# All products of weights in a hybrid decoder step as single fp32 matmuls instead of three fp32r passes, with a weight ring of eight whole units

## The chip, the cores and the metric

The kernel runs on one core of a Trainium2 chip. The metric is the device time of one execution in microseconds (us). A core has a matrix engine (TensorE, "PE" in the rows, its weight loads "PEld"), three engines for elementwise work (VectorE "DVE", ScalarE "ACT", GpSimd "POOL"), a queue engine (SyncE "SP") that here only issues DMAs, and 16 DMA engines. "fp32r" is the type of an fp32 operand that TensorE reads at reduced precision; the kernel before builds fp32 precision from it by splitting each operand into a high part of that type and the rest.

## The reference, cut to what matters

One layer over 1024 prompt tokens and 8 decoding samples (1032 columns in all), width 1024, all in fp32:

```python
x = x + 0.5 * ((silu(h @ w_gate) * (h @ w_up)) @ w_down)    # h = rmsnorm(x), D_FF 2816
proj = rmsnorm(x) @ w_in                                    # 1024 -> 2048: q, k, v, u
o_sb = stick_breaking(q, k, v, paged caches)                # samples: 8192 past keys and values each
o_ssm = s5(u), with gelu(y) * sigmoid(gelu(y) @ w_glu + b)  # 512 x 512
mk, mv = rmsnorm(mem) @ w_xk, rmsnorm(mem) @ w_xv           # 256 memory tokens
x = x + concat(rmsnorm(o_sb), rmsnorm(o_ssm)) @ w_out
x = x + cross_attend(rmsnorm(x) @ w_xq, mk, mv) @ w_xo
x = x + 0.5 * (second FFN like the first)
y = rmsnorm(x, g_final)
```

Outputs are y, the new keys and values, the SSM states and the memory's keys and values.

## The kernel before, in words

The program is a row of phases with a barrier between them (`build`, at the end): `samples_ahead`, `ffn1`, `project_in`, `attention`, `ssm`, `memory`, `mix`, `cross_queries`, `cross`, `add_product("xo")`, `ffn_by_seven("ffn2")`. Activations stand transposed in SBUF, `[128 partitions, 8 blocks, tokens]`, so a product is `matmul(bank, 128x128 piece of the weight, 128 x N columns of the operand)` summed over the blocks.

**Splitting.** `Stream` (from L44) holds the weights: SP loads a unit (128 x 1024 fp32, 512 KB) into a ring `raw` of two slots; ACT copies it to `whi`, type fp32r (L89); DVE computes `wlo = raw - whi` (L98); `whi` and `wlo` have three slots each. Activations are split alike: by ACT and DVE in `Late.hi`/`Late.lo` (L146, L151), in `samples_ahead` (`a_hhi` L1273, `a_hlo` L1493), in `ffn1` (`ffn_ghi` L1745, `ffn_glo` L1792), in `cross` (L3424, L3472), and in `ffn_by_seven` (L2093, L2189, L2194, L2117, L2275, L2126, L2288). `three_passes` is then every product of a weight:

```python
    pe.matmul(out, whi, rhi, start=first, stop=False)          # L121
    pe.matmul(out, whi, rlo, start=False, stop=False)          # L122
    return pe.matmul(out, wlo, rhi, start=False, stop=last)    # L123
```

**ffn1.** Tiles of 512 tokens; 11 groups of 256 hidden columns. The order is written out by `Timetable` in 132 ticks, 12 per group. In each tick TensorE does 8 products of 512 columns: ticks 0 to 7 of a group are gate and up units, 8 to 11 the down product. Beside it the samples' attention over the paged caches runs: DVE scores 7 samples x 32 chunks of keys (a multiplication L636 and a reduction L641 for each), TensorE weighs the values of 6 samples in 96 quads (L737; fp32 operands as they are, four 32-column strips side by side), about one quad a tick from tick 24 on. `ROOM` is how the chunks are dealt over the ticks of a group. Rings: keys `KR` = 4 chunks, values `VR` = 8 pages. DVE also multiplies silu and up (L1787), adds the down product into x (L1808), and splits (L98, L1792), all in one order.

**Other products.** `Project` serves `in` (16 units x 2 tiles of 512), `glu` (4 units x 3 tiles of 344, 4 blocks), `m` (16 units x 256 columns), `mix`, `xq`, `xo` (8 units x 3 tiles of 344 each). `ffn_by_seven` takes 1032 columns in 11 groups; gate and up are a Strassen-Winograd scheme of seven half-size products: per group 14 products of 2 x 4 matmuls with 258 columns, with sums of weights made on DVE (L2206, L2210), combinations of results on DVE (L2226), then 48 down matmuls with 344 columns, whose results DVE adds to x (L2282).

**Products of unsplit fp32 operands that both kernels have:** in `cross`, the scores (L3493: `mkT` x `qT`, 128x128 weight, 256 columns, 8 rounds of 8 matmuls) and the weighted values (L3524: `mv` x `pT`, 128x128 weight, 512 columns, 8 rounds of 4 matmuls, both loops in the code shown below).

Of the kernel before, what the change touches and what calls it, by code (L numbers as in the profile page):

```python
# [33 lines left out]
RAW_RING = 2  # L34
W_RING = 3
# [8 lines left out]
class Stream:  # L44


    def __init__(self, k, name, width=D, more=()):
        self.k, self.width = k, width
        self.slots = [k.raw[:, r] for r in range(RAW_RING)] + list(more)
        self.ring = len(self.slots)  # L50
        self.begun = name in k.landed_ahead
        self.name, self.split_ahead, self.first = name, k.SPLIT_AHEAD.get(name, 0), k.FIRST_SLOT.get(name, 0)
        self.landed = list(k.landed_ahead[name]) if self.begun else []
        self.landed += [k.sem(f"{name}_landed{r}") for r in range(len(self.landed), self.ring)]
        self.hi_done = k.sem(f"{name}_hi_done")
        self.lo_done = k.sem(f"{name}_lo_done")

    def slot(self, n, c):
        return n % self.ring if isinstance(n, int) else c % RAW_RING

    def credits_dve(self, dve):
        dve.sem_inc(self.lo_done, self.ring)

    def load(self, eng, n, c, src, shape=None):
        if self.begun and isinstance(n, int) and n < RAW_RING:
            return
        eng.wait_ge(self.lo_done, n + 1)
        s = self.slot(n, c)
        dst = self.slots[s][:, 0:self.width]
        if shape:  # L70
            dst = dst.rearrange("p (k m) -> p k m", k=shape)
        eng.dma_start(dst, src).then_inc(self.landed[s], 16)

    def next_stage(self, sp, count, stage):

        for n in range(RAW_RING):
            sp.wait_ge(self.lo_done, count + n + 1 + (self.ring - RAW_RING))
            self.k.load_ahead(sp, stage, n)

    def hi(self, act, n, c, turn, free=None, used=None):  # L80
        if isinstance(n, int) and n < self.split_ahead:
            act.wait_ge(self.k.hi_ahead[self.name], n + 1)
            act.sem_inc(self.hi_done, 1)
            return
        s = self.slot(n, c)
        act.wait_ge(self.landed[s], 16 * (n // self.ring + 1 if isinstance(n, int) else turn))
        if free is not None:
            act.wait_ge(free, used)
        act.activation(self.k.whi[(c + self.first) % W_RING][:, 0:self.width], self.slots[s][:, 0:self.width], ACT.Copy).then_inc(self.hi_done, 1)  # L89

    def lo(self, dve, n, c):
        dve.wait_ge(self.hi_done, n + 1)
        if isinstance(n, int) and n < self.split_ahead:
            dve.wait_ge(self.k.lo_ahead[self.name], n + 1)
            dve.sem_inc(self.lo_done, 1)  # L95
            return
        s = (c + self.first) % W_RING
        dve.tensor_tensor(self.k.wlo[s][:, 0:self.width], self.slots[self.slot(n, c)][:, 0:self.width],  # L98
                          self.k.whi[s][:, 0:self.width].bitcast(F32), ALU.subtract).then_inc(self.lo_done, 1)

    def ready(self, pe, n):
        pe.wait_ge(self.lo_done, n + 1 + self.ring)


def each_unit(eng, count, body):

    full = count // 6
    if full > 1:
        with eng.Fori(0, full) as i:
            for c in range(6):  # L110
                body(i * 6 + c, c, i * 3 + (c // 2 + 1))
# [233 lines left out]
class Project:  # L345
# [31 lines left out]
    def act(self, act, drain=None, ahead=True, beside=None):  # L377
# [16 lines left out]
        if ahead:  # L394
            self.act_ahead(act)
# [3206 lines left out]
```

## Time and profile before

| | us |
|---|---|
| median of three runs | 2798.66 (2787.14 to 2803.94) |
| span of the profiled execution, first to last instruction | 2784.2 |
| PE busy | 2595.4 (93%) |
| DVE busy | 2030.1 (73%) |
| ACT busy | 850.8 (31%) |
| DMA queues q1, q0 | 36.4% and 14.7% of 16 engines |

The execution that was profiled has no time of its own beside its span; the three runs lie 3 to 20 us above that span, the median 14.5. The page's PE time is a union of pipelined instructions whose ends are modelled: two matmuls that start 0.16 us apart show 0.32 us each. The pace is read from starts.

### The profile page before, as it was taken

What the parts mean: (1) busy time and instruction counts of PE and PEld (TensorE: products, weight loads), DVE (VectorE), ACT (ScalarE), POOL (GpSimd) and SP (SyncE); (2) the same over time, 40 slices, a digit from 0 to 9 for tenths busy, and PEclk for the clock granted to TensorE, in tenths of its full rate; (3) what the DMA queues carried; (4) which work ended last, traced back from release to release, by engine and by line L of the source; (5) the groups of instructions that cost most, each with busy time, mean ns of one, the idle gap of its engine ahead of it and who ended that gap; (6) DMA issues with size and microseconds to landing.
All of it is one profiled execution on the core that took longest, in us unless ns stands there. A gap on an engine that the chain in (4) does not pass through costs nothing. (4 is left out here: it accounts for less than half of the span.)

```text
span 2784.2 us, 46173 instructions
## 1 busy us (share of the span) xinstructions
PE 2595.4 (93%) x15819; PEld 2109.1 (76%) x15819; DVE 2030.1 (73%) x2952; ACT 850.8 (31%) x1540; POOL 317.7 (11%) x580
## 2 busy tenths in 40 slices
PE   6789899999999999998879889898979999999998
PEld 4457666666666667885555689885979999999998
DVE  6659999899998966687874472636477777777777
ACT  4331112111122124007962550423242222222225
POOL 1010032323223220220012000010000000000000
PEclk8889999999999999999999899999989999999999
DMA  9976599999899972552439641126111211111111
GB/s 356 339 259 203 175 335 329 331 307 327 305 330 332 321 237 105 152 155 42 156 134 330 227 135 46 46 99 238 42 31 47 59 47 45 45 45 45 57 49 77
DMA packets 347974, 483.07 MB, mean 174 GB/s; under 512 B 31848, under 2 KB 229349, under 8 KB 345870
## 3 DMA queue, kind: packets, MB, share of 16 engines
q1 hardware_dynamic: 304886, 338.15, 36.4%
q0 software_dynamic: 42496, 142.33, 14.7%
q8 instruction: 95, 1.56, 0.2%
q14 instruction: 89, 0.73, 0.1%
q10 hardware_dynamic: 408, 0.31, 0.0%
HBM read 455.97 MB, written 24.72 MB: 173 GB/s over the span
## 5 line engine op out<-in xcount | busy, mean ns | idle before, releaser
L121 PE MATMUL banks<-ffn_ghi,whi 128*128 128x344 f32 (+1 forms) x880 | 317.8, 361 | 19.1 <-DVE xT L2282 10.6
L89 ACT ACTIVATE whi<-raw 128x1024 fp32r<-128x1024 f32 (+1 forms) x114 | 117.4, 1040 | 670.0 <-PE banks L123 583.7
L123 PE MATMUL banks<-ffn_ghi,wlo 128*128 128x344 f32 (+1 forms) x880 | 310.2, 352 | 0.0
L122 PE MATMUL banks<-ffn_glo,whi 128*128 128x344 f32 (+1 forms) x880 | 309.4, 352 | 0.0
L121 PE MATMUL banks<-a_hhi,whi 128*128 128x512 f32 x704 | 287.3, 408 | 4.2 <-DVEq L95 3.4
L636 DVE TENSOR_TENSOR ffn_kt<-ffn_kt,ffn_q 128x1024 f32<-128x1024 f32 x224 | 272.5, 1216 | 25.6 <-DMA ffn_kt<-in_cache_k_dram 25.6
L623 POOL DMA_DIRECT2D ffn_vt<-in_cache_v_dram x384 | 206.0, 537 | 649.4 <-issue 643.7
L123 PE MATMUL banks<-a_hhi,wlo 128*128 128x512 f32 x704 | 278.1, 395 | 0.0
L122 PE MATMUL banks<-a_hlo,whi 128*128 128x512 f32 x704 | 277.8, 395 | 0.0
L641 DVE TENSOR_REDUCE ffn_z<-ffn_kt 128x16 f32<-128x1024 f32 x224 | 272.6, 1217 | 5.7
L121 PEld LDWEIGHTS banks<-ffn_ghi,whi 128*128 128x128 f32 x880 | 166.4, 189 | 66.1 <-issue 23.7
L121 PE MATMUL banks<-ffn_t_hi,whi 128*128 128x258 f32 x704 | 199.7, 284 | 1.8 <-DVE wlo L2189 1.0
L123 PE MATMUL banks<-ffn_t_hi,wlo 128*128 128x258 f32 x704 | 199.5, 283 | 0.0
L122 PE MATMUL banks<-ffn_t_lo,whi 128*128 128x258 f32 x704 | 199.5, 283 | 0.0
L121 PEld LDWEIGHTS banks<-a_hhi,whi 128*128 128x128 f32 x704 | 132.6, 188 | 79.9 <-issue 36.7
L98 DVE TENSOR_TENSOR wlo<-raw,whi 128x1024 fp32r<-128x1024 f32 (+1 forms) x114 | 137.1, 1204 | 67.7 <-ACT whi L89 67.6
L123 PEld LDWEIGHTS banks<-ffn_ghi,wlo 128*128 128x128 f32 x880 | 166.4, 189 | 15.9
L122 PEld LDWEIGHTS banks<-ffn_glo,whi 128*128 128x128 f32 x880 | 166.7, 189 | 15.2 <-issue 1.2
L2093 ACT ACTIVATE whi<-raw 128x512 fp32r<-128x512 f32 x132 | 80.5, 624 | 313.2 <-PE banks L123 129.2
L121 PE MATMUL banks<-ffn_b_hi,whi 128*128 128x258 f32 x528 | 151.8, 288 | 7.3 <-DVE ffn_g L2226 7.3
L123 PEld LDWEIGHTS banks<-a_hhi,wlo 128*128 128x128 f32 x704 | 132.6, 188 | 31.1
L122 PEld LDWEIGHTS banks<-a_hlo,whi 128*128 128x128 f32 x704 | 132.7, 189 | 30.0 <-issue 1.9
(508 smaller groups left out, 5857.2 us busy)
## 6 DMA issues: line engine op xcount, KB each, us to landing
ffn_kt<-in_cache_k_dram SPq DMA_DIRECT2D x448, 256.0 KB, 4.4
ffn_vt<-in_cache_v_dram POOLq DMA_DIRECT2D x384, 256.0 KB, 5.1
raw<-in_w_ffn_gate_dram SPq DMA_DIRECT2D x44, 512.0 KB, 5.0
raw<-in_w_ffn_up_dram SPq DMA_DIRECT2D x44, 512.0 KB, 5.1
raw<-in_w_ffn_down_dram SPq DMA_DIRECT2D x44, 512.0 KB, 4.8
last_kt<-in_cache_k_dram POOLq DMA_DIRECT2D x64, 256.0 KB, 3.1
s_vt<-in_cache_v_dram SPq DMA_DIRECT2D x64, 256.0 KB, 6.3
s_vt<-in_cache_v_dram POOLq DMA_DIRECT2D x64, 256.0 KB, 5.8
```

The lines of the kernel that those rows point to most:

```text
L89: act.activation(self.k.whi[(c + self.first) % W_RING][:, 0:self.width], self.slots[s][:, 0:self.width], ACT.Copy).then_inc(self.hi_done, 1)
L98: dve.tensor_tensor(self.k.wlo[s][:, 0:self.width], self.slots[self.slot(n, c)][:, 0:self.width], self.k.whi[s][:, 0:self.width].bitcast(F ...
L121: pe.matmul(out, whi, rhi, start=first, stop=False)
L122: pe.matmul(out, whi, rlo, start=False, stop=False)
L123: return pe.matmul(out, wlo, rhi, start=False, stop=last)
L623: pool.dma_start(self.vt[:, n % self.VR], self.values[:, ds(page, 1), :]).then_inc(self.v_in[n % self.VR], 16)
L636: v.tensor_tensor(keys, keys, q, ALU.mult).then_inc(self.k_times_q, 1)
L641: v.tensor_reduce(self.z[:, c * 16:(c + 1) * 16], self.kt[:, r].rearrange("p (h d) -> p h d", d=64), AX.X, ALU.add).then_inc(self.scored, 1)
L2093: act.activation(half_slot(self.whi, 7 * ph + o), SOURCE[o], ACT.Copy).then_inc(w_hi, 1)
```

## The change

`three_passes`, `whi`, `wlo` and all instructions that split are gone. Each product is one `pe.matmul` on fp32 operands as they are. `raw` is a ring of eight whole units in the place of two raw and six half results; SP waits on the PE's count of the unit that used the slot. The key ring is 8 chunks and the value ring 16 pages; `ROOM` is dealt anew. The activations' operands are made by one scaling instruction each, by ACT and DVE in turn (`Late`). In `ssm` the whole `w_glu` comes in one 1 MB DMA. In `ffn_by_seven` gate, up and down units have slots of their own (pairs 0, 1, 2 of the ring), the four sums of weights of a half stand in a buffer of their own, and the seven operands are all made in the phase before (`seven_ahead`). Some buffers move.

```diff
-RAW_RING = 2
-W_RING = 3
+RING = 8
...
     def ready(self, pe, n):
-        pe.wait_ge(self.lo_done, n + 1 + self.ring)
+        pe.wait_ge(self.landed[n % RING], 16 * (n // RING + 1))
...
     def load(self, eng, n, src, parts, until=None):
+        if n < self.ahead:
             return
+        if n >= RING:
+            sem, value = until or (self.used, (n - RING + 1) * self.per_unit)
+            eng.wait_ge(sem, value)
+        eng.dma_start(self.slot(n).rearrange("p (k m) -> p k m", k=parts), src).then_inc(self.landed[n % RING], 16)
...
-    def hi(self, act, m):
+    def scale_by_act(self, act, m):
...
-    def lo(self, v, m):
+    def scale_by_dve(self, v, m):
         t, k, t0, n = self.at(m)
+        v.tensor_scalar(self.operand_[:, k, t0:t0 + n], self.src(k, t0, n), self.gain(k), None, ALU.mult).then_inc(self.by_dve, 1)
...
-    ROOM = (26, 22, 19, 29, 26, 29, 19, 29, 12, 19, 19, 19)
+    ROOM = (52, 45, 45, 52, 52, 45, 45, 52, 25, 25, 25, 25)
...
-    KR = 4
-    VR = 8
+    KR = 8
+    VR = 16
```

In `ffn1`, TensorE's units (the down tiles alike):

```diff
-                        last = three_passes(pe, ps[bank], self.whi[n % 3][:, k * P:(k + 1) * P],
-                                            self.wlo[n % 3][:, k * P:(k + 1) * P], hhi[:, k, t * 512:(t + 1) * 512],
-                                            hlo[:, k, t * 512:(t + 1) * 512], k == 0, k == KD - 1)
+                        last = pe.matmul(ps[bank], w.slot(n)[:, k * P:(k + 1) * P], h[:, k, t * 512:(t + 1) * 512],
+                                         start=k == 0, stop=k == KD - 1)
```

In `ffn1`, VectorE's ticks:

```diff
...
-                        w.lo(v, n, n % 6)
...
-                        g_lo_tile(i, 0, at - 2)
-                        g_lo_tile(i, 1, at - 6)
```

In `samples_ahead`, ScalarE:

```diff
-                for m in range(KD):
-                    hi(m)
...
-                for m in range(KD, 2 * KD):
-                    hi(m)
...
-                self.hi_of_next(act, "ffn", 0)
```

In `ssm`, SP:

```diff
-                glu.sp(sp)
-                glu.w.next_stage(sp, 4, "m")
+                sp.dma_start(glu_w[:, :, :], a["w_glu"].rearrange("(k p) n -> p k n", p=P)).then_inc(q["glu_in"], 16)
+                sp.wait_ge(late_v.v_used, 16 * Values.COUNT)
+                for n in range(len(self.first_units["m"])):
+                    self.load_ahead(sp, "m", n, self.M_SLOT + n)
```

In `ffn_by_seven`, SP:

```diff
+                    if not is_first(i):
+                        sp.wait_ge(product_ps, i * OPS)
+                    pair(1, lambda f: gate_unit(up, i, f), KD)
+                    if not is_first(i):
+                        sp.wait_ge(down_ps, i * TILES_DOWN)
+                    pair(2, lambda f: down_unit(i, f), 1)
                     if not last:
+                        sp.wait_ge(product_ps, i * OPS + 7)
+                        pair(0, lambda f: gate_unit(gate, i + 1, f), KD)
```

VectorE there makes all four sums of a half at once:

```diff
+                    v.tensor_tensor(s1[ph], a21[ph], a22[ph], ALU.add).then_inc(s_sum, 1)
+                    v.tensor_tensor(s3[ph], a11[ph], a21[ph], ALU.subtract).then_inc(s_sum, 1)
+                    v.tensor_tensor(s2[ph], s1[ph], a11[ph], ALU.subtract).then_inc(s_sum, 1)
+                    v.tensor_tensor(s4[ph], a12[ph], s2[ph], ALU.subtract).then_inc(s_sum, 1)
```

and TensorE's seven products:

```diff
-                    for k in range(KH):
-                        for q in range(2):
-                            last = three_passes(pe, out[:, q], whi[:, k * P:(k + 1) * P], wlo[:, k * P:(k + 1) * P],
+                    for q in range(2):
+                        for k in range(KH):
+                            last = pe.matmul(out[:, q], w[:, k * P:(k + 1) * P], operand[j][:, k, q * S:(q + 1) * S],
+                                             start=k == 0, stop=k == KH - 1)
```

## Rows read from the trace of the kernel before

**Rows 1.** The page, busy time of each engine, share of the span, instructions.
```profile
PE 2595.4 (93%) x15819; PEld 2109.1 (76%) x15819; DVE 2030.1 (73%) x2952; ACT 850.8 (31%) x1540; POOL 317.7 (11%) x580
```

**Rows 2.** Stages: window, length, busy us (x instructions) of each engine, granted clock, DMA share, GB/s.
```profile
173.40:1077.00 903.60, 886.96 (x4012) 619.92 (x4012) 792.02 (x874) 169.17 (x213) 212.37 (x394) 0.99 0.83 283
...
1265.00:1445.00 180.00, 150.91 (x1317) 103.11 (x1316) 135.94 (x144) 154.66 (x363) 13.00 (x22) 0.98 0.31 88
...
2100.00:2766.00 666.00, 655.45 (x4910) 649.05 (x4909) 489.26 (x823) 179.88 (x305) 0.00 (x0) 1.00 0.15 46
```

**Rows 3.** PE starts in ffn1 (start, duration): passes of 512 columns around a quad.
```profile
623.58 0.40 PE L123 MATMUL banks<-a_hhi,wlo 128*128 128x512 f32 x1
623.90 1.07 PE L737 MATMUL banks<-ffn_vt,ffn_w 128*32 128x512 f32 x8
...
625.24 0.39 PE L122 MATMUL banks<-a_hlo,whi 128*128 128x512 f32 x1
...
630.35 0.40 PE L123 MATMUL banks<-a_hhi,wlo 128*128 128x512 f32 x1
630.68 1.07 PE L737 MATMUL banks<-ffn_vt,ffn_w 128*32 128x512 f32 x8
```

**Rows 4.** PE starts in ffn2 and memory: passes of 258, 344 and 256 columns.
```profile
2269.88 0.29 PE L122 MATMUL banks<-ffn_b_lo,whi 128*128 128x258 f32 x1
...
2288.53 0.32 PE L121 MATMUL banks<-ffn_ghi,whi 128*128 128x344 f32 x1
...
2294.05 0.32 PE L123 MATMUL banks<-ffn_ghi,wlo 128*128 128x344 f32 x1
...
1609.05 0.28 PE L121 MATMUL banks<-m_hhi,whi 128*128 128x256 f32 x1
...
1611.88 0.28 PE L121 MATMUL banks<-m_hhi,whi 128*128 128x256 f32 x1
```

**Rows 5.** PE in the cross phase, one round of fp32 products on unsplit operands.
```profile
1874.97 3.60 PE L3524 MATMUL banks<-c_pT,mv 128*128 128x512 f32 x8
1878.41 3.62 PE L3493 MATMUL banks<-mkT,x_qT 128*128 128x256 f32 x16
1881.86 1.04 PE L3508 MATMUL banks<-ident,c_p 128*128 128x128 f32 x8
```

**Rows 6.** The lines L3524 and L3493 over the whole trace: count, duration min/median/max.
```profile
L3524 PE MATMUL banks<-c_pT,mv x64: 592/592/1062, 1867.2 to 1927.0; 128*128 128x512 f32 x64
L3493 PEld LDWEIGHTS banks<-mkT,x_qT x128: 189/190/192, 1852.1 to 1905.6; 128*128 128x128 f32 x128
L3493 PE MATMUL banks<-mkT,x_qT x128: 378/379/383, 1852.2 to 1905.8; 128*128 128x256 f32 x128
```

**Rows 7.** DVE groups, 200 to 335 us: line, forms, count, busy, mean ns, idle before.
```profile
L641 DVE TENSOR_REDUCE ffn_z<-ffn_kt 128x16 f32<-128x1024 f32 x39 | 47.4, 1217 | 1.0
L1808 DVE SCALAR_TENSOR_TENSOR xT<-banks,xT 128x512 f32<-128x512 f32 x28 | 18.2, 678 | 0.0
L98 DVE TENSOR_TENSOR wlo<-raw,whi 128x1024 fp32r<-128x1024 f32 x9 | 10.9, 1216 | 0.0
```

**Rows 8.** DVE starts in ffn1: a chunk and the split of a weight unit.
```profile
207.00 1.22 DVE L636 TENSOR_TENSOR ffn_kt<-ffn_kt,ffn_q 128x1024 f32<-128x1024 f32 x1
...
209.39 1.21 DVE L98 TENSOR_TENSOR wlo<-raw,whi 128x1024 fp32r<-128x1024 f32 x1
210.52 1.22 DVE L636 TENSOR_TENSOR ffn_kt<-ffn_kt,ffn_q 128x1024 f32<-128x1024 f32 x1
```

**Rows 9.** Chain that ended last: the split before the down product, two successive groups of ffn2.
```profile
2540.59 0.77 DVE wlo L2194
...
2605.18 0.77 DVE wlo L2194
```

**Rows 10.** PE, before and after splits at stage edges [idle before, releaser].
```profile
161.29 0.76 PE L1622 MATMUL banks<-a_ac,a_sel 128*8 128x512 f32 x1 [5.10 <-ACT a_ac L1287]
...
173.47 0.50 PE L121 MATMUL banks<-a_hhi,whi 128*128 128x512 f32 x1 [3.39 <-DVEq L95]
...
1563.46 0.63 PE L121 MATMUL banks<-s_ghi,whi 128*128 128x344 f32 x1 [3.78 <-DVE s_glo L3007]
...
2039.73 0.92 PE L121 MATMUL banks<-ffn_b_hi,whi 128*128 128x258 f32 x1
```

More of the change, by code:

```diff
@@ L44 @@
 class Stream:
[L47 to L65, printed above, removed]
-            return
[L67 to L99, printed above, removed]
@@ L101, in ready, with __init__ @@
-    def ready(self, pe, n):
-        pe.wait_ge(self.lo_done, n + 1 + self.ring)
[L105 to L111, printed above, removed]
-    elif full:
-        for c in range(6):
-            body(c, c, c // 2 + 1)
-    for n in range(full * 6, count):
-        body(n, n % 6, n // 2 + 1)
-def three_passes(pe, out, whi, wlo, rhi, rlo, first, last):
-    pe.matmul(out, whi, rhi, start=first, stop=False)
-    pe.matmul(out, whi, rlo, start=False, stop=False)
-    return pe.matmul(out, wlo, rhi, start=False, stop=last)
+    def __init__(self, k, name, used, per_unit, first=0):
+        self.k, self.used, self.per_unit, self.first = k, used, per_unit, first
+        ahead = k.landed_ahead.get(name, ())
+        self.ahead = len(ahead)
+        self.landed = list(ahead) + [k.sem(f"{name}_landed{r}") for r in range(self.ahead, RING)]
@@ L125, with __init__ @@
 class Late:
-    def __init__(self, k, name, tiles, src, gain, hi, lo, square=None, acc=None, root=None, mean=None, banks=(), blocks=KD,
+    def __init__(self, k, name, tiles, src, gain, operand, square=None, acc=None, root=None, mean=None, banks=(), blocks=KD,
                  first=1):
@@ L379, in act @@
         T = len(self.tiles)
-        def hi(n, c, turn):
-            self.w.hi(act, n, c, turn, self.summed, n * T + T)
-        def step(n, c, turn):
-            self.half = turn - 1
+        if ahead and self.late and not self.prepared:
+            for m in range(0, self.late.count(), 2):
+                self.late.scale_by_act(act, m)
+            if self.late.has_root:
+                for t in range(T):
+                    self.late.squares(act, t)
+                for t in range(T):
+                    self.late.roots(act, t)
@@ L433, in dve @@
     def dve(self, v, drain=None, ahead=True, beside=None):
         T = len(self.tiles)
-        def step(n, c, turn):
+        if ahead and self.late and not self.prepared:
+            for m in range(1, self.late.count(), 2):
+                self.late.scale_by_dve(v, m)
+            if self.late.has_root:
+                for t in range(T):
+                    self.late.adds(v, t)
+        for n in range(self.count):
             if drain:
@@ new lines, in body @@
+                def body(i, last):
+                    if is_first(i):
+                        mean_of(0)
+                        mean_of(1)
+                    copy_first(i, 0)
+                    if is_first(i):
+                        mean_of(2)
+                        for t, (t0, n) in enumerate(tiles):
+                            act.wait_ge(late.averaged, t + 1)
+                            act.activation(root[:, t0:t0 + n], mean[:, t, 0:n], ACT.Abs_reciprocal_sqrt).then_inc(late.rooted, 1)
+                    for n in range(4):
+                        silu_of(i, n)
+                    copy_first(i, 1)
+                    if last:
@@ L2311, in _ @@
[L2311 to L2327 removed]
+                weight_sums(0, 0)
```

768 lines of the change are left out of this document (229 added, 539 removed).

## The prediction

> **What bounds the kernel now.** I read the busy times first, then the stages, then the starts of single matmuls. TensorE is busy for 93% of the span, VectorE for 73%, ScalarE for 31% [rows 1]. By stages, TensorE fills 887 of 904 us of ffn1 and 655 of 666 us of the second FFN; VectorE fills 792 and 489 [rows 2]. So TensorE is the bound of the stages with weight products, with one qualification: busy time hides waits shorter than a matmul's latency, so the pace has to be read from starts.
>
> A pass of 512 columns starts 0.2323 us after the one before it (from 625.24 to 630.35, 22 intervals) [rows 3], one of 258 columns after 0.1203 us (from 2269.88 to 2288.53, 155 intervals), one of 344 after 0.1577 us (35 intervals to 2294.05), one of 256 after 0.118 us (24 intervals from 1609.05) [rows 4]. Three passes make a product: 0.697, 0.361, 0.473 and 0.354 us.
>
> **What one fp32 product costs.** The old kernel has such products in its cross phase. The code issues 4 x 8 = 32 matmuls at L3524 and 8 x 8 = 64 at L3493; the trace has 64 and 128 [rows 6]: each fp32 matmul runs as two records, each with its own weight load. A round of 8 records with 512 columns takes from 1874.97 to 1878.41, 0.430 us each; a round of 16 with 256 columns takes 3.45 us to 1881.86, 0.2156 us each [rows 5]. A product is therefore 0.859 us at 512 columns and 0.431 at 256. The line through both (0.000835 us per column and record) gives 0.578 us at 344 and 0.435 at 258; no row shows these two dense, and I bound them by the neighbours, 0.431 below and 0.859 above, taking the line because both its ends are dense runs of the same form. The change of a product is
>
> - 512 columns: 0.859 - 0.697 = +0.162 us
> - 344: 0.578 - 0.473 = +0.105 us
> - 258: 0.435 - 0.361 = +0.074 us
> - 256: 0.431 - 0.354 = +0.077 us
>
> A weight load beside a record lasts 190 ns, less than the 216 ns between the shortest [rows 6], so it stays hidden at 256 columns and above. The Trainium skill speaks against the change more strongly: its page "FP8 and Floating Point Precision", section "TensorE Precision Notes", says that true fp32 takes four passes through the array. If each were as dear as an fp32r pass here, a product would gain one pass, +0.232 us at 512; the rows show two records that cost 1.85 passes each, 3.7 together, so the trace nearly agrees and I use the rows.
>
> **The price on TensorE.** Products by width, from the loops: 512 columns, 1056 in ffn1 and 256 in `in`, 1312; 344 columns, 48 + 3 x 192 + 528 = 1152; 258 columns, 11 x 112 = 1232; 256 columns, 128. The price is 1312 x 0.162 + 1152 x 0.105 + 1232 x 0.074 + 128 x 0.077 = 213 + 121 + 91 + 10 = 435 us. All of it is on the path as far as TensorE had no waits that it can give up.
>
> **What is given back.** The splits go, and with them waits of TensorE.
>
> In ffn1 the products were 1056 x 0.697 = 736 us. The 96 quads cost 1.2 us each: the pass two after that of 623.58 starts at 625.24, 1.66 us later in place of 0.46 [rows 3], 115 us in all; sums, triangles and columns I estimate at 20 us (28 records of 512 columns at 0.43 us and small ones). That is 871 of 903.3 us; some 32 us are waits. They sit where VectorE is full: a chunk takes 2.39 us, a weight split 1.13 [rows 8], and the groups of 200 to 335 us show VectorE with hardly any idle time [rows 7]. Per group VectorE has 22.6 chunks (32 x 12 / 17) = 54 us, 16 additions at 0.65 = 10, 4 products 2.6, some 4 for softmax work (an estimate), and splits 6 x 1.13 + 4 x 0.65 = 9: 80 us against 67 for TensorE without quads. After the change VectorE has 71 and TensorE 12 x 8 x 0.859 = 82 and 96 with quads, so 29 of the 32 us go and 3 are kept. The new stage is 907 + 135 + 3 = 1045 us. DMA traffic stays the same in a longer stage (283 GB/s now [rows 2], 245 then), and both cache rings double, so I charge nothing for DMA. If that cover failed, the ends would be 0 and the 32 us that I take as waits now. SP's queue holds key loads behind weight loads that now wait for the end of a tick; eight chunks ahead are over four ticks, some 28 us, so VectorE doesn't run dry.
>
> In the second FFN a group repeats after 64.59 us [rows 9], its products are 112 x 0.361 + 48 x 0.473 = 63.1, so 1.4 us are waits. New: 112 x 0.435 + 48 x 0.578 = 76.5 and a wait of 0.5, giving back 0.9 x 10 = 9 us. The first group lasts 2766 - 2039.7 - 10 x 64.6 = 80 us [rows 2, 10], 17 more than its products, because operands are split there while TensorE waits; they are ready in the new kernel, only the root mean square and the first combinations remain, and I keep 7: 10 us back. The new stage is 726 + 91 + 55 - 19 = 853 us.
>
> At the edges: in `samples_ahead` TensorE waits 5.1 us for a copy that stands behind eight splits on ScalarE, and 3.4 before ffn1 behind the split of the first unit [rows 10]; I take 6 back (ends 0 and 8.5). Before glu it waits 3.8 us for the split of gT [rows 10], behind a chain of three copies and subtractions; the new `w_glu` load of 1 MB is issued before the last three quads and could be late by as much as it saves: I take 5 back (ends -3 and 7). At the starts of `in`, `mix`, `xq`, `xo` and ffn2 one split of a pair falls away, about 1 us each with the rest of the gap a barrier, and one more at the columns of the samples before `xo`: 6. Attention (180 us [rows 2]) has no product of weights and no edit; 0.
>
> The sum is 29 + 19 + 6 + 5 + 6 = 65 us back, 435 - 65 = +370 us. On the profiled span that is 2784.2 + 370 = 3154; the runs shown have a median 14.5 us above the span, so the forecast is 2798.7 + 370 = **3169 us**, 13% slower. A measurement of this kernel tells about 1% from no change.
>
> **The rivals.**
>
> *Waits stay (8%).* TensorE keeps all its waits, since most of them are barriers and banks that come free, or new ones replace them (late ring loads, sums of weights made at once before the products that need them). Price 435 us, 3234 us. For it: only 28 of the 65 us are waits named in rows; against it: VectorE loses 9 of 80 us a group exactly where it was full.
>
> *Four passes at full price (4%).* The dense fp32 stream runs slower than the short rounds in cross, a pass more per product: 1312 x 0.232 + 1152 x 0.158 + 1232 x 0.120 + 128 x 0.118 = 650 us, less 65, 3384 us. This is the skill's rule taken literally. Against it: 16 records in a row keep 0.2156 us [rows 5], and all 64 of L3524 have a median of 592 ns that is also the minimum [rows 6].
>
> *More comes back (4%).* The new kernel loses all waits of ffn1 and the second FFN and the barriers' gaps shrink, 100 us back instead of 65: 3134 us, in the range.
>
> *The other side: splitting was the bound (2%).* The two records of an fp32 matmul in cross would be an effect of those operands, and the new products would run as one record, 0.430, 0.289 and 0.217 us. TensorE then saves 1312 x 0.267 + 1152 x 0.184 + 1232 x 0.144 + 128 x 0.138 = 757 us, VectorE becomes the bound of ffn1 at 11 x 71 = 781 us, where TensorE would need 1056 x 0.430 + 135 = 589, so some 190 are not had: 2799 - 567 = some 2230 us. It decides once a product costs less than its three passes plus 65 us / 3824 = 0.017 us of waits, 0.714 us at 512 columns; the row says 0.859.
>
> **How the numbers follow.** Forecast 82%, waits stay 8%, four passes 4%, more back 4%, other side 2%. Within the forecast the uncertain terms are the line for 344 and 258 columns (0.01 us on 2384 products, 24 us), quads and sums (10 us), the ring loads and first groups (20 us), and the offset between span and median (15 us). The range is 3110 to 3240, which takes in the first and third rivals and leaves some 12% out. Faster by over 1%: 0.02. Within 1%: 0.01, since no case ends there. Slower: 0.97.
>
> **What would show it.** The matmul records of weights should be 2 x 3824 in place of 3 x 3824, starting 0.43 us apart at 512 columns, 0.289 at 344, 0.217 at 258. ffn1 should last about 1045 us, `in` some 225, a group of the second FFN 77. VectorE should lose all instructions of L98, L151, L1493, L1792, L2189, L2194, L2275, L2288 and L3472 and be busy for under 1850 us, and its idle time in ffn1 should be waits for TensorE. Wrong would be: one record per product; starts 0.46 us apart; VectorE full in ffn1; TensorE waiting for a DMA of raw in ffn1 or of w_glu for more than a few us.

## The result: 12% slower, and the profile after

The changed kernel takes 3143.75 us (median of 4 runs, 3131.74 to 3144.74) where the kernel before took 2794.62 beside it: a ratio of 1.123, 95% interval 1.119 to 1.127. The forecast was 3169 us in 3110 to 3240, so the sign, the size and the range held; the time came out 25 us below the forecast. The profiled execution took 3131.74 us, with a span of 3130.1.

First the page of the kernel after, busy times, against [rows 1]:

```profile
PE 2995.8 (96%) x11995; PEld 1776.1 (57%) x11995; DVE 1664.6 (53%) x2463; ACT 527.3 (17%) x1078; POOL 317.1 (10%) x580
```

TensorE has 3824 instructions fewer and is busy 400 us longer: two records a product in place of three, each dearer. VectorE lost 489 of 2952 instructions and 365 us, ScalarE 323 us of busy time, and the kernel is slower nevertheless. That is the reading of the case in one line: the engine that was relieved was not the one that ends last.

The stages of both FFNs (columns as in [rows 2], from the first weight product to the first instruction of the next stage):

```profile
169.40:1210.35 1040.95, 1037.99 (x2957) 421.61 (x2957) 701.45 (x767) 78.95 (x106) 211.77 (x395) 1.00 0.73 246
2268.94:3112.06 843.12, 843.12 (x3524) 670.65 (x3523) 391.90 (x662) 67.04 (x119) 0.00 (x0) 1.00 0.13 40
```

TensorE fills 1038.0 of 1041 us of ffn1 and all of the second FFN, at the full clock. VectorE, which filled 792 of 903.6 us of ffn1 before, is at 701 of 1041. The starts of TensorE in ffn1, against [rows 3]:

```profile
643.37 7.13 PE L1697 MATMUL banks<-a_h,raw 128*128 128x512 f32 x16
650.43 1.07 PE L639 MATMUL banks<-ffn_vt,ffn_w 128*32 128x512 f32 x8
651.43 7.13 PE L1697 MATMUL banks<-a_h,raw 128*128 128x512 f32 x16
```

and in the second FFN, against [rows 4]:

```profile
2618.46 3.64 PE L2044 MATMUL banks<-ffn_t,ffn_sums 128*128 128x258 f32 x16
2621.94 3.64 PE L2044 MATMUL banks<-ffn_b,ffn_sums 128*128 128x258 f32 x16
2625.42 27.92 PE L2095 MATMUL banks<-ffn_gh,raw 128*128 128x344 f32 x96
```

A round of 8 products of 258 columns starts every 3.48 us, so a record is 0.2175 us and a product 0.435. The 48 products of 344 columns take 27.76 us to the next start, 0.578 each. In ffn1 a tick of eight products and a quad lasts 8.06 us. Where no quad stands between (29 records from 299.65 us take 12.61, the last of them 0.59 long) a record is 0.429 us, so the 16 of a tick are 6.87 us and the quad costs the other 1.19; a product is 0.859. The times of the three products and of the quad are those of the prediction: the line drawn through 512 and 256 columns held at both widths that no row had shown dense.

The chain that ended last, in order of time (start, length, what), against [rows 9]:

```profile
2319.66 27.76 PE banks L2095 x96
2347.42 48.72 PE banks L2044 x224
```

Before, this chain went through the splits on VectorE; now it is TensorE alone, and a group is 27.76 + 48.72 = 76.48 us where it was 64.59. There is no gap left in it to give back. What the others now wait for in ffn1 (engine, line, what for: us, times, longest), first VectorE, then ScalarE:

```profile
DVE xT L1648 <- PE banks L1720: 123.7, 95, 7.7
DVE ffn_gh L1632 <- PE banks L1697: 118.4, 37, 9.2
DVE ffn_kt L538 <- DMA ffn_kt<-in_cache_k_dram: 56.7, 13, 25.8
```

```profile
ACT ffn_silu L1603 <- PE banks L1697: 618.0, 44, 55.8
```

Both wait for TensorE's banks, VectorE for late keys too. At the two edges of ffn1 its own waits are these (idle time before an instruction in brackets), against [rows 10]:

```profile
161.00 1.07 PE L1498 MATMUL banks<-a_wide,a_hT 128*32 128x256 f32 x16 [0.88 <-DMA a_wide<-in_w_in_dram]
163.75 1.07 PE L1498 MATMUL banks<-a_wide,a_hT 128*32 128x256 f32 x16 [1.68 <-DMA a_wide<-in_w_in_dram]
...
169.40 15.83 PE L1697 MATMUL banks<-a_h,raw 128*128 128x512 f32 x33 [2.84 <-PEq L3184]
1210.35 6.88 PE L370 MATMUL banks<-in_h,raw 128*128 128x512 f32 x12 [2.96 <-ACT in_h L88]
```

The 5.10 us behind the copies of ScalarE and the 3.39 us behind the split are gone, but 2.56 us for a late DMA and 2.84 us for the barrier stand in their place: of 8.5 us of these waits 3.1 come back. The first product of ffn1 starts 4.1 us earlier (169.40 against 173.47).

### The profile page after: what moved, and what is told of

Same layout as the page of the kernel before. It is cut to its first block and busy times, and to the rows that moved or that the text cites. A ratio compares the mean times of both kernels' runs of the same rounds, so it can differ in the third digit from the quotient of the medians.

```text
span 3130.1 us, 36805 instructions
## 1 busy us (share of the span) xinstructions
PE 2995.8 (96%) x11995; PEld 1776.1 (57%) x11995; DVE 1664.6 (53%) x2463; ACT 527.3 (17%) x1078; POOL 317.1 (10%) x580
## 5 line engine op out<-in xcount | busy, mean ns | idle before, releaser
L1697 PE MATMUL banks<-a_h,raw 128*128 128x512 f32 x1408 | 623.0, 598 | 2.8 <-PEq L3184 2.8
L1697 PEld LDWEIGHTS banks<-a_h,raw 128*128 128x128 f32 x1408 | 263.8, 191 | 357.0 <-issue 336.1
L1720 PE MATMUL banks<-ffn_gh,raw 128*128 128x512 f32 x704 | 310.5, 596 | 0.0
L2095 PE MATMUL banks<-ffn_gh,raw 128*128 128x344 f32 x1056 | 307.2, 453 | 0.0
L2095 PEld LDWEIGHTS banks<-ffn_gh,raw 128*128 128x128 f32 x1056 | 201.1, 190 | 102.7
L2044 PE MATMUL banks<-ffn_t,ffn_sums 128*128 128x258 f32 x1056 | 236.9, 381 | 0.0
L1720 PEld LDWEIGHTS banks<-ffn_gh,raw 128*128 128x128 f32 x704 | 131.9, 190 | 176.7 <-issue 171.6
L370 PE MATMUL banks<-x_o,raw 128*128 128x344 f32 x768 | 227.2, 459 | 3.4 <-ACT x_o L88 2.1
L370 PE MATMUL banks<-in_h,raw 128*128 128x512 f32 x512 | 221.8, 596 | 3.0 <-ACT in_h L88 3.0
L2044 PEld LDWEIGHTS banks<-ffn_t,ffn_sums 128*128 128x128 f32 x1056 | 200.7, 190 | 29.0
L2044 PE MATMUL banks<-ffn_b,raw 128*128 128x258 f32 x704 | 161.6, 383 | 0.0
L2897 DVE TENSOR_TENSOR xT<-xT,banks 128x344 f32<-128x344 f32 x48 | 24.6, 513 | 180.1 <-PE banks L370 180.1
```

What stands on the lines that cost most here:

```text
L370: i = pe.matmul(self.k.ps[self.bank(n, t)][:, 0:size], w, self.operand_[:, k, t0:t0 + size], start=k == 0, stop=k == self.blocks - 1)
L1697: last = pe.matmul(ps[bank], w.slot(n)[:, k * P:(k + 1) * P], h[:, k, t * 512:(t + 1) * 512], start=k == 0, stop=k == KD - 1)
L1720: j = pe.matmul(ps[DOWN[m]], w.slot(n0 + f)[:, k * P:(k + 1) * P], gh[:, f, t * 512:(t + 1) * 512], start=f == 0, stop=f == 1)
L2044: last = pe.matmul(out[:, q], w[:, k * P:(k + 1) * P], operand[j][:, k, q * S:(q + 1) * S], start=k == 0, stop=k == KH - 1)
L2095: ins = pe.matmul(ps[DOWN[m]][:, 0:n], raw[2][f][:, k * P:(k + 1) * P], gh[:, f, t0:t0 + n], start=f == 0, stop=f == 1)
```

## The experiments

Each kernel ran beside the kernel before on its own chip; a ratio is to that.

### Which part of the 86 us that came back is the splits'?

By medians the change costs 3143.75 - 2794.62 = 349 us. The products alone should cost 435, so 86 us came back, give or take the 10 us of the ratio's interval. Two runs take the change apart in the two possible orders: fp32 products with the splits kept, and three passes with the splits gone.

**Splits kept, one fp32 product.** The kernel before with one edit:

```diff
-    pe.matmul(out, whi, rhi, start=first, stop=False)
-    pe.matmul(out, whi, rlo, start=False, stop=False)
-    return pe.matmul(out, wlo, rhi, start=False, stop=last)
+    return pe.matmul(out, whi.bitcast(F32), rhi.bitcast(F32), start=first, stop=last)
```

It leaves the low parts out of the products, though they are still made.

> The kernel before with all its splits, rings and waits, and one fp32 matmul on the high parts in place of the three passes; the low parts are made and not used, so the products lack them. Theory (the pace of TensorE sets the time, and waits go because TensorE is longer than the 80 us of VectorE per group of ffn1): the full price of 435 us is there and most waits of ffn1 go with it, only those at the edges of stages and in the first group of the second FFN stay: span 3145 to 3165 us, ffn1 from its first product to that of `in` 1040 to 1050. Rival (the waits went because the splits went): 3200 to 3220 us, ffn1 1065 or more.

It took 3181.42 us (ratio 1.135, 1.129 to 1.141): between the two theories. Its stages of the FFNs, with the same edges as in the kernel after:

```profile
182.20:1237.90 1055.70, 1047.26 (x2956) 422.36 (x2957) 802.75 (x877) 171.22 (x218) 212.32 (x394) 1.00 0.74 242
2308.30:3161.30 853.00, 846.25 (x3523) 669.28 (x3522) 547.67 (x903) 212.64 (x358) 0.00 (x0) 0.99 0.13 40
```

ffn1 is 15 us longer than in the kernel after, the second FFN 10. Waits of TensorE at the edges of ffn1 in this run:

```profile
PE banks L121 <- DVE in_hlo L149: 5.1, 1, 5.1
PE banks L1620 <- ACT a_ac L1285: 4.6, 1, 4.6
PE banks L121 <- DVEq L95: 3.4, 1, 3.4
```

The last two are the waits of [rows 10] back at their places (the 3.4 us behind the first split, the 4.6 us behind the copy); they stand ahead of the first product and so outside the 15 us. The first is the split at the start of `in`, 5.1 us where the kernel after waits 2.96. The largest part of the 15 us is none of them: 8 us are waits for pages of values in TensorE's quads, which the run under "The rings of the cache" puts down to the deeper value ring and not to the missing splits.

VectorE works in the window at 803 of 1056 us, as it did at 792 of 904, and still has room. ffn1 costs 147 us more than before where its products cost 171, so 24 of the 38 us that ffn1 gives back in the kernel after come by the slower products alone, without removing a split. By medians: fp32 products cost 3181 - 2794 = 388 us where 435 were due, so 47 us come back with every split still made; the rest of the change gives another 38. The interval of this ratio is 17 us on either side, so 47 and 38 are not told apart. The spans of the two profiled runs stand further apart, 49.6 us, 12.8 of them ahead of ffn1, whose first product stands at 182.2 us here and at 173.5 in the kernel before with the same code up to there; so I read the medians.

**Three passes, no splits.** The kernel after with three fp32r passes a product, on a constant tile in place of the weights and a broadcast column of it in place of the operand (no rounded copy of either exists there, so the products are those of ones):

```diff
+def passes(pe, out, w, r, start, stop):
+    for p in range(3):
+        i = pe.matmul(out, K[0].ones_r[:, :], K[0].ones_r[:, 0:1].to_broadcast([P, r.shape[-1]]),
+                      start=start and p == 0, stop=stop and p == 2)
+    return i
```

> The kernel after with three fp32r passes per product on a constant tile of ones in place of one fp32 matmul; everything else, loads and waits too, as after, and no product is computed. It is the new ring and the absence of splits at the old pace of TensorE. Theory: 3130 less the price of 435 us, plus some waits in the first two groups of ffn1 where VectorE needs 71 us and TensorE 67: 2700 to 2720 us. If the waits went only because TensorE became longer, they come back: 2770 to 2790 us. If the new structure costs something of its own (a late ring load, the sums of weights made at once): above 2790.

It took 2608.35 us (ratio 0.931, 0.927 to 0.935), 92 us under the lower end of the theory. The starts in ffn1 say why:

```profile
627.00 5.51 PE L50 MATMUL banks<-ones 128*128 128x512 f32 x24
632.44 1.06 PE L650 MATMUL banks<-ffn_vt,ffn_w 128*32 128x512 f32 x8
633.43 5.51 PE L50 MATMUL banks<-ones 128*128 128x512 f32 x24
```

A tick of 24 passes and a quad takes 6.43 us; before it took 6.78 (from 623.90 to 630.68 in [rows 3]). These stand-ins are not as dear as real passes, which the next runs measure. Until then 2608 says nothing about splits.

**What a pass costs, by what it reads.** Matmuls alone, no stage of the kernel:

> No stage of the kernel: fp32r matmuls alone at 512, 344 and 258 columns, 72 of each kind, in this order of tiles: raw_r/x_r (eight weight slices in turn, a real operand), same_r/x_r (one slice again and again), raw_r/row_r (operand with a stride of zero), same_r/row_r, onew_r/x_r (weights of ones), raw_r/onex_r (operand of ones), onew_r/onex_r, same_r/onex_r with a stride of zero. It asks why the unsplit passes of ones ran at 0.218 to 0.223 us where real passes take 0.232. Theory A (changing weight slices cost the 10 to 14 ns): the kinds with one slice run at 0.218, all others at 0.232. Theory B (reading the moving operand costs it): the two kinds with a stride of zero run at 0.218. Theory C (the values): the kinds with ones are faster. At 258 columns the same with 0.113 and 0.123 us.

The rows of 512 and 344 columns, 72 passes of each kind (tiles: operand, weights):

```profile
47.43 16.48 PE L95 MATMUL banks<-x_r,raw_r 128*128 128x512 f32 x72
63.75 16.48 PE L95 MATMUL banks<-x_r,same_r 128*128 128x512 f32 x72
80.07 15.90 PE L95 MATMUL banks<-row_r,raw_r 128*128 128x512 f32 x72
95.81 15.91 PE L95 MATMUL banks<-row_r,same_r 128*128 128x512 f32 x72
111.56 16.48 PE L95 MATMUL banks<-x_r,onew_r 128*128 128x512 f32 x72
...
176.26 11.21 PE L95 MATMUL banks<-x_r,raw_r 128*128 128x344 f32 x72
187.30 11.20 PE L95 MATMUL banks<-x_r,same_r 128*128 128x344 f32 x72
198.34 10.86 PE L95 MATMUL banks<-row_r,raw_r 128*128 128x344 f32 x72
```

The tiles of ones are `onew_r` and `onex_r`. From start to start a group of 512 columns takes 16.32 us, 0.2267 a pass, whichever weights it loads (an operand of ones takes 16.48 us too); with an operand of stride zero it takes 15.74, 0.2186. Theory B holds in kind: a moving operand of 512 different columns costs 0.008 us a pass more than one column read again and again; changing weights and values cost nothing at this width. But a real pass in the kernel takes 0.2323, and the 72 passes in the run by widths (below) seemed to, 16.74 us from start to start. Another run asked for that:

> No stage of the kernel: matmuls alone, 72 of each kind, at 512 columns and then at 258: fp32r on a real operand (raw_r/x_r), fp32 on a real operand (raw/x), fp32r with one weight slice as before it (same_r/x_r), fp32r with a stride of zero (raw_r/row_r), fp32 with a stride of zero (raw/out), fp32r with weights of ones (onew_r/x_r). It asks whether what a moving operand costs in fp32r (0.2267 us against 0.2186 with a stride of zero) is there in fp32 too. Theory (the operand's fetch costs it, for each pass alike): fp32 at 512 columns falls from 0.858 a product by at least 0.008 with a stride of zero. Rival (the slower fp32 records cover the fetch): less than 0.002 apart. The pace of fp32r on a real operand should fall on 0.2267 or on 0.2325, as in the two jobs before.

```profile
49.09 16.48 PE L95 MATMUL banks<-x_r,raw_r 128*128 128x512 f32 x72
65.41 61.96 PE L95 MATMUL banks<-x,raw 128*128 128x512 f32 x144
126.80 16.90 PE L95 MATMUL banks<-x_r,same_r 128*128 128x512 f32 x72
143.54 15.90 PE L95 MATMUL banks<-row_r,raw_r 128*128 128x512 f32 x72
159.28 62.24 PE L95 MATMUL banks<-out,raw 128*128 128x512 f32 x144
```

The groups of fp32r differ, 16.48 us for 72 passes behind fp32r and 16.90 behind a stretch of fp32, but this is no second pace. The starts of the single records show where the 0.42 us are: behind fp32 the first pass starts 0.03 us after the last fp32 record, where records of fp32 stand 0.429 apart, and the second pass 0.63 us after the first; from the fourth on they start 0.2267 apart, as in the group behind fp32r. So the fp32 group ends in the rows 0.4 us early, the next one begins 0.4 us early, and together they take what they take apart. It is the same in the run by widths.

Alone, a real pass of 512 columns therefore takes 0.2267 us, and the kernel's 0.2323 are not explained by the quads either: before the first quad, which starts at 344.3 us, 274 passes from 173.81 us stand 0.2333 apart, and in `in`, which has no quads, 670 passes from 1108.37 us stand 0.2333 apart with nothing between them. Why a real pass is slower in the kernel stays open. The stand-ins are not slower there: they start 0.219 us apart in ffn1, 0.2186 alone. The fp32 records gain nothing by a stride of zero: 144 take 61.96 us on a real operand and 62.24 with stride zero, so there the rival's number holds, less than 0.002 apart.

In the kernel, then, a real pass costs more than its stand-in by 0.2323 - 0.2186 = 0.0137 us at 512 columns; at 344 by 0.1577 - 0.1486 = 0.0091 (10.70 us from 198.34 to the next start, over 72); at 258 by 0.1203 - 0.1133 = 0.0070 (8.16 us over 72); at 256 I take 0.006. Three passes each: 3 x (1312 x 0.0137 + 1152 x 0.0091 + 1232 x 0.0070 + 128 x 0.006) = 114 us. With real passes and no splits the kernel would take some 2608 + 114 = 2722 us. This is worked out, not run: the operands would have to be rounded copies, and those are the splits. It puts the splits, together with the new rings and loads, at about 72 us beside three passes.

The two orders are 72 us for the removal and 14 for the slower products, or 47 for the slower products and 38 for the removal. Each second number is what is left of 86, so that they add up checks nothing. What they show is that at least half of the waits can be removed in either way, and only once. And neither 72 nor 38 is the splits' alone: waits for pages of values are in both, 16 and 8 us of them by the profiled executions.

### One product, alone, by width

> A kernel of matmuls alone: for 512, 344, 258, 256, 192, 128 and 64 columns, 24 fp32 matmuls and then 72 fp32r ones back to back, a new 128x128 weight for each, no product of the reference computed. Theory: an fp32 record starts 0.4294 us after the one before at 512 columns, 0.289 at 344, 0.217 at 258, two records a matmul, and three fp32r passes are cheaper at all widths of this kernel. If the 14 to 19 ns that an fp32r pass costs above N/2.4 come from traffic on SBUF in the full kernel, they are gone here (0.2157 at 512, 0.110 at 258) and the price would be larger alone; if they belong to the pass, 0.232, 0.158 and 0.120 again, and fp32 becomes the cheaper form somewhere near 100 columns.

```profile
103.30 10.53 PE L85 MATMUL banks<-x,raw 128*128 128x256 f32 x48
113.48 8.98 PE L85 MATMUL banks<-x_r,raw_r 128*128 128x256 f32 x72
122.30 7.96 PE L85 MATMUL banks<-x,raw 128*128 128x192 f32 x48
129.97 8.31 PE L85 MATMUL banks<-x_r,raw_r 128*128 128x192 f32 x72
138.12 5.54 PE L85 MATMUL banks<-x,raw 128*128 128x128 f32 x48
143.42 8.23 PE L85 MATMUL banks<-x_r,raw_r 128*128 128x128 f32 x72
```

Each pair is 24 products: 48 records of fp32 against 72 passes. At 256 columns they take 10.53 against 8.98 us; at 192 it turns, 7.96 against 8.31, and at 128 it is 5.54 against 8.23. The order of the widths is as expected, the crossing is not: it lies between 192 and 256 columns, where I had expected 100. The reason is in the rows of 192 and 128: a pass of fp32r costs the same at both (8.31 and 8.23 us for 72; single passes start 0.112 us apart in both), so a third fewer columns save it nothing, while the fp32 records go from 0.162 to 0.112 us. At 64 columns both forms start at 0.112 us again; the fp32r group there is no measure of more, since its granted clock falls from 1.0 to 0.5 (2.4 to 1.2 GHz) at 160.2 us, with no gap of TensorE before it, and its passes then stand 0.213 us apart. No product of weights in this kernel is narrower than 256, so none of them is on the side where fp32 wins.

### The rings of the cache

The changed kernel with the old ring sizes:

```diff
-    KR = 8
-    VR = 16
+    KR = 4
+    VR = 8
```

> The changed kernel with the two rings of the cache back at their old sizes (4 key slots in place of 8, 8 value slots in place of 16), nothing else. Theory (the rings carry nothing: TensorE fills every stretch of ffn1 and its waits for cache pages are under 2 us in all): 3130 to 3155 us, within 0.3% of the changed kernel, ratio to before 1.12 to 1.126. Rival (the deeper rings are part of the 90 us that came back): ffn1 gets waits of TensorE for ffn_vt or of VectorE for ffn_kt that reach the products, 10 to 30 us more, 3155 to 3175 us.

3143.41 us (ratio 1.123, 1.119 to 1.126), against 3143.75: the medians show no difference, with intervals of 10 us on either side. All that the view of waits names for pages of values in ffn1 of this run is:

```profile
PE banks L639 <- DMA ffn_vt<-in_cache_v_dram: 1.5, 3, 0.8
```

That view has only the time in which TensorE is seen idle, and the modelled ends of matmuls hide the rest. The starts tell more. Once a sample two quads stand in a row and take eight pages, the whole old value ring. One such place in the kernel before (the next matmul starts at 684.26 us), in this run (759.61) and in the kernel after (611.76):

```profile
678.97 1.91 PE L737 MATMUL banks<-ffn_vt,ffn_w 128*32 128x512 f32 x12
682.35 1.98 PE L737 MATMUL banks<-ffn_vt,ffn_w 128*32 128x512 f32 x4 [1.47 <-DMA ffn_vt<-in_cache_v_dram]
```

```profile
754.19 2.50 PE L639 MATMUL banks<-ffn_vt,ffn_w 128*32 128x512 f32 x12
757.48 2.20 PE L639 MATMUL banks<-ffn_vt,ffn_w 128*32 128x512 f32 x4 [0.80 <-DMA ffn_vt<-in_cache_v_dram]
```

```profile
609.91 1.92 PE L639 MATMUL banks<-ffn_vt,ffn_w 128*32 128x512 f32 x16
```

From start to next start the six places take 27.5 us in the kernel before, 19.6 in the run with the splits kept, 21.4 here, and 11.1 in the kernel after, 1.85 each. So in the profiled executions the old rings cost 10 us in ffn1, which lasts 1051.4 us here and 1041.0 in the kernel after, and that is the rival's lower end. The medians neither confirm nor exclude it: the execution of the kernel after that was profiled took 3131.7 us, its other three 3143.5 to 3144.7. So the rings are worth up to some 10 us, small beside the 349 of the change; that they carry nothing is not shown.

### How far the time falls when passes go

These ask what stands behind TensorE, which the change left untouched. The kernel after with one pass on constants (the stand-in of above, once):

> The kernel after with one fp32r pass per product on a constant tile of ones, no product computed: what bounds when TensorE is quick. Theory: VectorE fills ffn1 (11 groups x 71 us = 780 us) and TensorE waits there for drained banks; the second FFN falls to 36 to 45 us a group; span 2000 to 2100 us. Rival (the DMA queues or an order of waits bound soon below today's time): ffn1 over 830 us, span over 2200.

2117.99 us in one run, 16 us of span above the theory's range. ffn1 lasts 791 us and a group of the second FFN 38 to 40 (the first 48), both near what was said. In its stretch from 200 to 900 us VectorE is busy for 627 us and TensorE, at a granted clock of 0.76, for 427; TensorE's longest wait is for VectorE:

```profile
PE banks L50 <- DVE xT L1664: 136.4, 49, 20.0
```

With real operands, from the kernel before. **The first pass alone**, which leaves out both passes with low parts:

```diff
-    pe.matmul(out, whi, rhi, start=first, stop=False)
-    pe.matmul(out, whi, rlo, start=False, stop=False)
-    return pe.matmul(out, wlo, rhi, start=False, stop=last)
+    return pe.matmul(out, whi, rhi, start=first, stop=last)
```

> The kernel before with one fp32r pass a product (high weights by high operand); the two passes with the low parts are left out, all high and low parts are still made. Theory (behind TensorE stands VectorE, with 80 us a group of ffn1): ffn1 keeps 880 to 900 us though TensorE needs only 1056 x 0.232 + 135 = 380 there, the second FFN falls to some 520 us, the whole to 2250 to 2400 us. Rival (TensorE's passes are the bound even then): the time falls by two thirds of all passes, 1300 us, to under 1600 us.

2493.93 us in one run, above the range of the theory and far from the rival. Two windows, one in each FFN:

```profile
200.00:900.00 700.00, 458.99 (x1468) 211.80 (x1470) 654.55 (x713) 130.35 (x167) 165.23 (x308) 0.81 0.87 301
1820.00:2470.00 650.00, 395.05 (x1764) 345.81 (x1762) 535.18 (x902) 206.63 (x355) 0.00 (x0) 0.69 0.18 52
```

ffn1 went nearly as said: it lasts 871 us (first products at 173.2 and 1044.3 us; 880 to 900 were expected) and VectorE fills 94% of the window. The miss is in the second FFN: some 650 us where I said 520. Neither engine is full there; they wait for each other in turn (TensorE for `ffn_u` 64.4 us, for `ffn_g` 62.3, for `xT` 55.5, for the low part of `g` 45.5), and the granted clock is down to 0.69. My number took VectorE's load for the length of a stage that is a chain.

**No low parts made either.** Each subtraction of the kernel before becomes an increment of its semaphore behind the same wait, of which one stands for fifteen:

```diff
-        dve.tensor_tensor(self.k.wlo[s][:, 0:self.width], self.slots[self.slot(n, c)][:, 0:self.width],
-                          self.k.whi[s][:, 0:self.width].bitcast(F32), ALU.subtract).then_inc(self.lo_done, 1)
+        dve.sem_inc(self.lo_done, 1)
```

> As the run with the first pass alone, and the low parts aren't made either: each subtraction becomes a semaphore increment at its place behind the same waits, the high copies on ScalarE stay. Theory: VectorE is the bound of ffn1 with 71 us a group, 781 us; the whole comes near the run with one unsplit pass (2118 us), 2120 to 2200 us, faster than both kernels. Rival (the order of waits written for three passes holds it, not VectorE's load): within 40 us of the run with the first pass alone.

2319.72 us (ratio 0.829, 0.826 to 0.831): faster than both kernels by far, but 120 us over the upper end of the theory. ffn1 lasts 824 us where VectorE's load gave 781. More of the miss is in the second FFN, 555 us against 440 in the run with one unsplit pass; there ScalarE still makes the high copies (busy for 206 us against 64), and which wait costs how much was not taken apart. These waits are named in the whole run:

```profile
DVE ffn_kt L636 <- DMA ffn_kt<-in_cache_k_dram: 98.3, 42, 25.3
```

```profile
PE banks L121 <- DVE xT L1808: 96.6, 43, 9.3
PE banks L737 <- DMA ffn_vt<-in_cache_v_dram: 45.9, 56, 3.5
```

Now pages of the cache are late for both engines. So the rings, which showed nothing by medians in the changed kernel, were tried where they should count, in the 32 KB that the low twin of ffn1's operand had:

```diff
-    KR = 4
-    VR = 8
+    KR = 6
+    VR = 16
...
-        self.kt = k.at(f"{name}_kt", [P, self.KR, self.KC * 512])
+        self.kt = k.place(f"{name}_kt", [P, self.KR, self.KC * 512], 32)
...
-        self.hlo = place("a_hlo", [P, KD, NP], 32, F32R)
+        self.hlo = self.hhi
```

> As the run without low parts, with the 32 KB of the high operand's low twin in ffn1 given to the cache rings: 6 key slots in place of 4, 16 value slots in place of 8. In that run TensorE waited 45.9 us for ffn_vt and VectorE 98.3 us for ffn_kt. Theory (the rings are too short for ffn1 once TensorE is quick): 20 to 60 us less than its 2320, 2260 to 2300 us. Rival (the DMA engines' rate bounds it, 309 GB/s at a share of 0.88, or the 25 us waits at the change of a sample, which no slot cures): within 10 us of 2320.

2293.61 us (ratio 0.820, 0.817 to 0.823), 26 us less, and the two intervals don't touch; the two kernels ran on different chips, each beside the kernel before. The waits of the two engines:

```profile
DVE ffn_kt L636 <- DMA ffn_kt<-in_cache_k_dram: 80.2, 27, 24.6
```

```profile
PE banks L737 <- DMA ffn_vt<-in_cache_v_dram: 2.3, 4, 1.2
```

TensorE's waits for values went from 45.9 to 2.3 us. VectorE's for keys fell by 18 only, and the longest is still 24.6 us; whether more slots would shorten that one was not tried. ffn1 is 24 us shorter (800 against 824). Which of the two rings gives it was not taken apart. This version beats both kernels, at a price that has to be said: it computes all products of weights with one fp32r pass on rounded operands and drops the low parts that the kernel before carries.

## Why the prediction was right

Point by point, in its own order.

**The price.** 435 us on TensorE: right. The changed kernel's products take 0.859, 0.578 and 0.435 us at 512, 344 and 258 columns, each the number of the prediction. A group of the second FFN is 112 x 0.435 + 48 x 0.578 = 76.5 us by the sum and 76.48 by the chain. Two records a product, each with its own weight load (11995 of both on the page), and none of the loads shows in the pace.

**What is given back.** The prediction had 65 us; by medians it was 435 - 349 = 86, by the profiled spans 435 - (3130.1 - 2784.2) = 89. This term was mis-sized, by 21 us of the medians, and that is nearly all of the 25 us by which the forecast lay high; the other 4 are the base, 2798.66 us in the runs shown and 2794.62 beside the new kernel. By stage, in the profiled runs, with the price of each stage less what it grew by:

| stage | grew by, us | price | back | predicted back |
|---|---|---|---|---|
| up to ffn1 | -4.1 | 0 | 4 | 6 |
| ffn1 | +132.5 | 171 | 38 | 29 |
| `in` | +39.8 | 41 | 2 | 1 |
| attention to glu | -1.9 | 0 | 2 | 5 |
| glu to the second FFN | +62.9 | 75 | 13 | 5 |
| second FFN | +116.7 | 147 | 30 | 19 |

In ffn1 the prediction kept 3 us of waits and 20 for sums and triangles; the stage is 1056 x 0.859 + 96 x 1.19 = 1021 us and 20 more, so no wait is left; and the gap ahead of `in` shrank from 5.13 us to the 2.96 above. The old stage had some 4 us more of waits than the sum had found by difference. But the prediction had the place of these waits half wrong. It put all 32 us where VectorE is full; 16 of them were waits for pages of values at the six places with two quads in a row (27.5 us before, 11.1 after), behind DMAs and not behind VectorE. Of these 16 the slower products take some 6 to 8 and the deeper value ring the rest, a ring to which the prediction gave no gain. In the second FFN a group gives back 13.3 - 11.9 = 1.4 us, all of its waits and not 0.9, and the first group gives back 15 rather than 10. From glu on, 7 of the 13 us are at the memory products of 256 columns (+3.0 us for a price of 10), where the prediction had none. In both FFNs the size fails in the same way: where TensorE becomes slower by a fifth beside a lighter VectorE, no wait for VectorE is left, and what I kept of the waits, with the 4 us that the sum had not found, was worth most of the 21 us.

**The front and glu.** The 6 us ahead of ffn1 were 4: a late DMA and the barrier stand where the copies were. At glu 2 of 5 us came, by the length of the stages from attention on. That a load could be late by as much as a split saves was weighed for glu and not for this place.

**The rivals.** Waits stay (3234 us): out; the run with the splits kept shows that they don't stay even with every split made. Four passes at full price (3384): out, two records of 0.429 us. The Trainium skill's page "FP8 and Floating Point Precision", section "TensorE Precision Notes", gives true fp32 as four passes. The trace shows two records, and 0.859 us is 3.7 passes of 0.2323; a quarter of it, 0.215 us, is a little less than the fastest fp32r pass measured here (0.2186), and whether a record is two passes inside no run shows. More comes back (3134): this is the side on which it ended, 10 us from the median. The value ring's 8 to 10 us, for which no term of the prediction stands, are part of the way there. Splitting was the bound (2230): out for this change. But its second half, that VectorE is next in ffn1 once a product is cheap, is what the runs with one pass show: 94% of VectorE's time there.

**VectorE.** The prediction said under 1850 us; it is 1665, and most of its idle time in ffn1 is for TensorE's banks, as said (242 us in the two lines of its waits for them, 57 for keys). The prediction's reading of VectorE as nearly full before was right (650 of 700 us from 200 to 900 us, by its busy time in that window), and so was that this didn't matter.

## What to carry to other kernels

Before an accuracy split is exchanged for fp32 products, measure both per product at the widths in use: here three fp32r passes win at 256 columns and above (0.697 against 0.859 us at 512 in the kernel) and fp32 at 192 and 128, where a pass takes 0.112 us whatever its width. The work that the exchange saves on VectorE and ScalarE counts only as far as TensorE waits for it, and the slower products remove about half of these waits by themselves (47 of 86 us), so don't count the relief twice. Read short waits from starts: the view of waits named 1.5 us for pages of values where the starts show 10. Rings that show nothing by medians while TensorE is the bound gave 26 us once it wasn't: try them again after the bound has moved.

## What was not expected of the hardware

- A real fp32r pass of 512 columns takes 0.2267 us alone and 0.2323 to 0.2333 in the kernel, also where no fp32 record and no quad is near. Stand-ins with a stride of zero (0.2186 and 0.219) and fp32 records (0.429) are as fast in the kernel as alone. What slows the real pass is open: traffic of the other engines and other tiles from pass to pass were not tried apart.
- Where fp32r follows fp32 in a trace, the first fp32r record is shown 0.4 us early and the second 0.63 us after it. Over 72 passes this looks like a slower pace, 0.2325 for 0.2267, and is none. Read a pace from the starts inside a group, not from its ends.
- An fp32r operand with a stride of zero is read faster: 0.2186 us a pass against 0.2267, at 344 columns 0.1486 against 0.1533 (11.04 us from start to start over 72). For fp32 there is no such gain (0.431 against 0.429). A stand-in for a product must read what the product reads, or its time is 4% off, here 114 us.
- A pass of fp32r isn't cheaper at 128 columns than at 192 (0.112 us both). At 344 columns there are two paces: 0.1533 us with real tiles in one run, 0.158 with a tile of ones there (11.52 us for 72 where the others took 11.21), and also 0.158 with real tiles in the run by widths. Nothing here explains it.
- Where TensorE has gaps its granted clock is lower. The mean over the span, where 1.0 is its level of 2.4 GHz and 0.5 that of 1.2, is 0.98 for the changed kernel (busy for 96%), 0.83 without low parts (71%), 0.80 with the deeper rings (68%), and 0.69 in the second FFN of the run with the first pass alone. These are mixtures of both levels. Part of what fewer passes save goes to this; how much was not measured.
